# A decoder layer on eight cores: the first supertile's groups ahead of the second x tiles, and identity products in TensorE's waits

### What is the reference?

```python
# x (16, 2048, 1024), mem (16, 256, 1024), one layer
h = rms_norm(x, pre_norm_g)
a_u, a_v, sq, sk, sv, mq, z = split(h @ w_in, [512, 512, 256, 128, 128, 256, 1024])
# A: chunks of 128 tokens, 4 channel groups x 128
vg = layer_norm_per_group(gelu(a_v)) * v_norm_g + v_norm_b
sv_ = einsum('gts,bnsgc->bntgc', tril(w_spatial), vg) + b_spatial
y_a = gelu(a_u) * sv_
# B: window of 128, 4 q heads on 2 kv heads x 64, relative bias and sinks
p = exp(logits + bias - m);  y_b = (p / (sum(p) + exp(sink - m))) @ v
# C: 4 heads x 64 over 256 memory tokens
mk, mv = split(rms_norm(mem, mem_norm_g) @ w_mem_kv, 2)
y_c = softmax(mq @ mk.T * 64 ** -0.5) @ mv
y = concat([y_a, y_b, y_c]) * silu(z)
out = x + rms_norm(y @ w_out, post_norm_g)
```

### What was edited?

Supertile 0's 22 groups all run ahead of the second x tiles; the memory tiles become tiles 4 to 7 of the ring and the second x tiles 8 to 11. Memory keys and values, the first exponentials, the transposes of the second x tiles and six groups of supertile 1 follow, and all logits of supertile 0's memory attention and window tile 1 now stand ahead of the loop. The memory tiles go on GpSimd's queue between pieces of W_in. The constants on SyncE's queue wait for the seventh scaled tile, two masks are loaded once and broadcast, and b_spatial comes broadcast by DMA instead of by a product. The memory keys use other PSUM banks, and memT shares memory with E instead of Em. A new function, stay_busy, multiplies the identity by itself (128 x 512) into a bank that nothing reads: 20 of them ahead of and between the first transposes, ten in each of two late steps, and six in the tail. One small Gelu at the start loads ScalarE's table. The order of VectorE follows; its diff is cut.

```diff
-PRO = ([(0, j) for j in (0, 1, 2, 3, 5) + G_U] + [(1, j) for j in (0, 1, 2, 3, 5)] + [(0, j) for j in G_V]
-       + [(0, j) for j in (7, 14, 15, 16, 17, 18, 19, 20, 21)] + [(1, 4)])
+PRO = ([(0, j) for j in (0, 1, 2, 3, 5) + G_U + G_V + (7,) + G_Z[4:8] + G_Z[0:4]] + [(1, j) for j in (0, 1, 2, 3, 5, 4)])
...
     def tensor(q):
+        def stay_busy(o, count):
+            for _ in range(count):
+                q.matmul(out=o[:].rearrange("p (a b) -> p a b", a=4), lhsT=ident_bf[:],
+                         rhs=ident_bf[:].unsqueeze(1).to_broadcast([P, 4, P]), start=True, stop=True)
...
         q.wait_ge(v_ident, 1)
+        stay_busy(bk[B_D], 8)
         for ja in range(4):
             transposes(ja)
-        for j in (0, 1, 2, 3, 5):
+            stay_busy(bk[B_D], (5, 3, 1, 3)[ja])
+        for j in (0, 1, 2, 3, 5) + G_U + G_V:
             project(0, j)
-        project(0, G_U[0])
-        project(0, G_U[1])
         transposes(4)
-        project(0, G_U[2])
+        project(0, G_SV)
         transposes(5)
-        project(0, G_U[3])
+        for c in range(4, 8):
+            project(0, G_Z[c])
         transposes(6)
+        project(0, G_Z[0])
         transposes(7)
-        for j in (0, 1, 2, 3, 5):
-            project(1, j)
-        for j in G_V:
-            project(0, j)
-        project(0, G_SV)
-        project(0, G_Z[4])
-        project(0, G_Z[5])
+        for c in range(1, 4):
+            project(0, G_Z[c])
+        mem_kv(0)
+        window_logits(0)
+        mem_kv(1)
+        spatial_bias()
+        mem_logits(0, 0)
         transposes(8)
+        mem_logits(0, 1)
         transposes(9)
-        project(0, G_Z[6])
+        mem_logits(0, 2)
         transposes(10)
-        project(0, G_Z[7])
         transposes(11)
-        mem_kv(0)
-        mem_kv(1)
-        project(0, G_Z[0])
-        project(0, G_Z[1])
-        window_logits(0)
-        project(0, G_Z[2])
-        mem_logits(0, 0)
-        project(0, G_Z[3])
-        mem_logits(0, 1)
-        spatial_bias()
+        project(1, 0)
+        mem_logits(0, 3)
+        project(1, 1)
+        window_logits(1)
+        project(1, 2)
+        project(1, 3)
+        project(1, 5)
         project(1, G_V[0])
...
             if len(g) > 3:
                 project(*g[3])
+            if w1 is not None:
+                q.wait_ge(a_lg, lg_sw(w1, 0) + 1)
+                stay_busy(bk[B_LG + lg_sw(w1, 0) % 2], 4)
             y_transposes(n)
+            if w1 is not None:
+                stay_busy(bk[B_LG + lg_sw(w1, 0) % 2], 6)
...
             out_project(k, 0)
+            if k == LAST + 1:
+                stay_busy(bk[B_LG + lg_sw(NT - 1, 0) % 2], 6)
...
     def scalar(q):
...
+        q.wait_ge(g_mh, 1)
+        q.activation(out=warm[:], in_=mhalf[:], func=AF.Gelu_apprx_tanh)
...
         mem_k(0)
-        mem_k(1)
-        project(0, G_Z[0])
-        project(0, G_Z[1])
         q.wait_ge(d_ebias, 16)
         q.activation(out=EBT[:], in_=EBT[:], func=AF.Exp).then_inc(a_const, 1)
         q.wait_ge(d_sinks, 16)
         q.activation(out=esink[:], in_=esink[:], func=AF.Exp).then_inc(a_const, 1)
-        window_exp(0, 0)
-        window_exp(0, 1)
+        for kv in range(2):
+            window_exp(0, kv)
+        mem_k(1)
         mem_exp(0, 0)
+        square(8)
         mem_exp(0, 1)
-        project(0, G_Z[2])
-        project(0, G_Z[3])
+        square(9)
+        mem_exp(0, 2)
+        square(10)
+        square(11)
+        project(1, 0)
+        mem_exp(0, 3)
+        project(1, 1)
+        for kv in range(2):
+            window_exp(1, kv)
+        project(1, 2)
+        project(1, 3)
+        project(1, 5)
         project(1, G_V[0])
...
     def gpsimd(q):
...
         load_win(2)
-        for n in range(4, 8):
-            load_x(q, n)
         load_win(3)
-        load_win(4)
         for i in range(3):
             q.memset(Vaug[i][:], 1.0)
...
+        load_win(4)
+        for i in range(2):
+            load_xa(q, 4 + i, mem_d[i * P:(i + 1) * P, :])
         load_win(5)
-        for ja in range(4, 8):
-            rms(ja)
+        for i in range(2, 4):
+            load_xa(q, 4 + i, mem_d[i * P:(i + 1) * P, :])
+        load_win(6)
         q.dma_start(out=wmem_bf[:].rearrange("p k c -> p (k c)"), in_=wmem_d).then_inc(d_wmem, 16)
-        load_win(6)
-        for n in range(4):
-            rstd(n)
+        rstd(0)
+        rms(4)
+        rstd(1)
+        rms(5)
+        load_x(q, 4)
+        load_x(q, 5)
+        rstd(2)
+        rstd(3)
+        rms(6)
+        rms(7)
+        load_x(q, 6)
+        load_x(q, 7)
         for ja in range(8, 12):
             rms(ja)
```

More of the change, by code:

```diff
@@ L58, in seq_x @@
 def seq_x(n):
-    return n if n < 8 else n + 4
+    return n if n < 4 else n + 4
 def lg_sw(n, kv):
@@ L68, in lg_sw @@
     if n == 1:
-        return 6 + kv
+        return 10 + kv
     return 12 + 4 * (n - 2) + kv - (2 if n >= NT - 2 else 0)
@@ L76, in lg_mem @@
     if s == 0:
-        return 2 + i if i < 4 else 4 + i
+        return 2 + i
     k = 4 * (s - 1) + i // 2
@@ L105, in build_program @@
     wsT_d = din("wsT", [P, 512])
-    cmask_d = din("cmask", [P, 512])
-    bsrow_d = din("bsrow", [1, 512])
+    cmask_d = din("cmask", [P, P])
+    bsb_d = din("bsb", [P, 512])
     ebias_d = din("ebias", [P, 1024])
-    emask_d = din("emask", [P, 1024])
+    emask_d = din("emask", [P, 256])
     sinks_d = din("sinks", [P, 4])
@@ L138, in build_program @@
     junk = sb("junk", [P, D], BF16)
+    warm = sb("warm", [P, 4])
     ssA = ring("ssA", [P, 1], F32, 4)
@@ L157, in build_program @@
     E0 = ring("E0", [P, 512], F32, 2)
-    E = ring("E", [P, 512], BF16, 8)
+    E = sb("E", [P, 8, 512], BF16)
     Em = [sb("Em0", [P, 4, 2, 512], BF16), wmem_bf[:].rearrange("p (h m) c -> p h m c", h=4)]
@@ L171, in build_program @@
     wsT_f = xd[0][:, 0:512]
-    cmask_f = xd[0][:, 512:1024]
+    cmask_f = xd[0][:, 512:640]
+    emask_f = xd[0][:, 640:896]
     wsm = xd[1][:, 0:512]
@@ L175, in build_program @@
     ones_f = xd[1][:, 640:768]
-    bsrow = tO[0:1, 0:512]
-    memT = Em[0][:].rearrange("p h m c -> p (h m) c")
+    bsb = tO[:, 0:512]
+    memT = E[:]
     bk = [nc.alloc_psum_tensor(f"bk{i}", [P, 512], F32) for i in range(8)]
@@ L194, in build_program @@
     d_ident, d_gpre, d_gmem, d_gpost, d_vgcol = sem("d_ident"), sem("d_gpre"), sem("d_gmem"), sem("d_gpost"), sem("d_vgcol")
-    d_sinks, d_ebias, d_emask = sem("d_sinks"), sem("d_ebias"), [sem("d_emask0"), sem("d_emask1")]
-    d_wsT, d_cmask, d_vbcol, d_bsrow = sem("d_wsT"), sem("d_cmask"), sem("d_vbcol"), sem("d_bsrow")
+    d_sinks, d_ebias, d_emask = sem("d_sinks"), sem("d_ebias"), sem("d_emask")
+    d_wsT, d_cmask, d_vbcol, d_bsb = sem("d_wsT"), sem("d_cmask"), sem("d_vbcol"), sem("d_bsb")
     p_tr, p_pj, p_mkv, p_lg = sem("p_tr"), sem("p_pj"), sem("p_mkv"), sem("p_lg")
@@ L206, in build_program @@
         sem("v_sp"), sem("v_E"), sem("v_den"), sem("v_rden"), sem("v_pvs"), sem("v_rdm"), sem("v_pvm"), sem("v_ctr"))
-    v_o, v_fin, v_ident, v_wsm, v_wsT, v_bias, v_bias1, v_ebt = (
-        sem("v_o"), sem("v_fin"), sem("v_ident"), sem("v_wsm"), sem("v_wsT"), sem("v_bias"), sem("v_bias1"), sem("v_ebt"))
+    v_o, v_fin, v_ident, v_wsm, v_wsT, v_bias, v_ebt = (
+        sem("v_o"), sem("v_fin"), sem("v_ident"), sem("v_wsm"), sem("v_wsT"), sem("v_bias"), sem("v_ebt"))
+    g_mh = sem("g_mh")
     g_ms, g_ra, g_rr, g_va, g_rs, g_ya, g_s2, g_r2, g_ones = (
@@ L220, in xa_tile @@
     def xa_tile(ja):
-        if 4 <= ja < 8:
-            return xa[ja % 4], d_xw[ja % 4], 16
-        return xa[ja % 4], d_xa[ja % 4], 16 * (ja // 4 + (1 if ja < 4 else 0))
+        if 4 <= ja < 12:
+            return xa[ja % 4], d_xw[ja % 4], 16 * (ja // 4)
+        return xa[ja % 4], d_xa[ja % 4], 16 * (ja // 4 - 1 if ja >= 12 else 1)
     def load_xa(q, ja, src):
@@ L264, in load_residual @@
                 q.wait_ge(v_bias, 1)
+                q.wait_ge(v_ebt, 2)
             q.dma_start(out=xd[n % 2][:], in_=x_d[n * P:(n + 1) * P, :]).then_inc(d_xd[n % 2], 16)
@@ L272, in sync @@
         q.dma_start(out=gmem[:], in_=gmem_d).then_inc(d_gmem, 16)
-        for i in range(4):
-            load_xa(q, 8 + i, mem_d[i * P:(i + 1) * P, :])
+        q.wait_ge(v_xs, 7)
         q.dma_start(out=wsT_f, in_=wsT_d).then_inc(d_wsT, 16)
         q.dma_start(out=cmask_f, in_=cmask_d).then_inc(d_cmask, 16)
-        q.dma_start(out=bsrow, in_=bsrow_d).then_inc(d_bsrow, 16)
-        q.dma_start(out=vbcol[:], in_=vbcol_d).then_inc(d_vbcol, 16)
+        q.dma_start(out=emask_f, in_=emask_d).then_inc(d_emask, 16)
         q.dma_start(out=EBT[:], in_=ebias_d).then_inc(d_ebias, 16)
         q.dma_start(out=esink[:], in_=sinks_d).then_inc(d_sinks, 16)
-        for h in range(2):
-            q.dma_start(out=tA[h][:], in_=emask_d[:, h * 512:(h + 1) * 512]).then_inc(d_emask[h], 16)
+        q.dma_start(out=bsb, in_=bsb_d).then_inc(d_bsb, 16)
+        q.dma_start(out=vbcol[:], in_=vbcol_d).then_inc(d_vbcol, 16)
         load_x(q, 8)
```

(145 more changed lines are left out.)

### What does the profiler show before the change?

One profiled execution on the slowest core, in us unless ns is written; L12 is line 12 of the kernel. 1 busy time (PEld: TensorE's weight loads), 2 busy tenths in 40 slices (PEclk: granted clock), 3 DMA queues, 4 the chain that ended last, 5 costly groups with the idle time before them and its releaser, 6 DMA issues.

```text
span 550.2 us, 11750 instructions; the slowest of 8 cores (547.0 to 550.2 us)
## 1 busy us (share of the span) xinstructions
PE 502.4 (91%) x3224; PEld 245.2 (45%) x3224; DVE 356.1 (65%) x990; ACT 337.1 (61%) x578; POOL 158.8 (29%) x257
## 2 busy tenths in 40 slices
PE   1788798898999999999999999999999999998874
PEld 1344363443454444544454445444454445443331
DVE  2341743567656876688557855687668857776685
ACT  4152615677567767776677756786678755685522
POOL 3630610223313421234223431342123412332131
PEclk9999979799999999999999999999999999998999
DMA  7999994341654444445542574344434342222234
GB/s 184 155 244 214 220 228 100 97 128 43 172 103 114 134 135 135 116 135 136 134 134 61 123 175 104 97 136 134 135 117 135 96 95 78 79 77 77 78 120 187
DMA packets 43121, 71.09 MB, mean 129 GB/s; under 512 B 27953, under 2 KB 28081, under 8 KB 42162
## 3 DMA queue, kind: packets, MB, share of 16 engines
q1 hardware_dynamic: 41042, 59.34, 38.2%
q0 software_dynamic: 2016, 11.01, 11.0%
HBM read 56.18 MB, written 16.78 MB: 133 GB/s over the span
## 4 chain that ended last, share of the span: by engine, by line
PE 71%; DVE 8%; issue 7%; ACT 5%; DMA 4%; POOL 3%; SPq 1%; DVEq 0%; POOLq 0%; ACTq 0%
PE bk L325 34%; PE bk L493 16%; PE bk L332 8%; PE bk L341 3%; PE bk L419 2%; DMA sb_gpost<-gpost 2%; DVE sb_vhat L812 2%; DVE sb_xs L770 1%; ACT sb_junk L596 1%; POOL sb_rs L1039 1%; DMA sb_xa<-x 1%; DVE sb_tO L886 1%; PE bk L462 1%; PE bk L408 1%; PE bk L471 1%
## 5 line engine op out<-in xcount | busy, mean ns | idle before, releaser
L325 PE MATMUL bk<-sb_hT,sb_win_bf 128*128 128x512 bf16 x1088 | 260.4, 385 | 4.0 <-DVE sb_hT L780 3.2
L325 PEld LDWEIGHTS bk<-sb_hT,sb_win_bf 128*128 128x128 bf16 x1088 | 101.0, 99 | 113.3 <-issue 14.1
L493 PE MATMUL bk<-sb_wout_bf,sb_yT 128*128 128x512 bf16 x512 | 121.8, 381 | 7.4 <-DVE sb_tO L886 5.5
L1047 POOL TENSOR_TENSOR sb_yT<-sb_tA,sb_gu 128x512 bf16<-128x512 f32 x32 | 50.2, 1570 | 91.8 <-DVE sb_tA L831 80.5
L493 PEld LDWEIGHTS bk<-sb_wout_bf,sb_yT 128*128 128x128 bf16 x512 | 47.2, 98 | 66.2 <-issue 15.8
L886 DVE TENSOR_TENSOR sb_tO<-bk,sb_gpost 128x512 f32<-128x512 f32 x64 | 43.9, 686 | 45.2 <-ACT sb_junk L675 43.0
L675 ACT ACTIVATE sb_junk<-bk 128x512 bf16<-128x512 f32 x64 | 38.2, 597 | 52.8 <-PE bk L493 49.6
L332 PE MATMUL bk<-sb_win_bf,sb_hT 128*128 128x512 bf16 x256 | 60.1, 380 | 0.0
L892 DVE SCALAR_TENSOR_TENSOR sb_xd<-sb_tO,sb_r,sb_xd 128x1024 f32<-128x1024 f32 x32 | 41.1, 1284 | 13.9 <-POOL sb_r L1059 10.7
L841 DVE TENSOR_TENSOR sb_E<-sb_E,sb_EBT 128x512 bf16<-128x512 f32 (+1 forms) x64 | 44.8, 741 | 0.1
L831 DVE SCALAR_TENSOR_TENSOR sb_tA<-bk,sb_vgcol,sb_biasA 128x128 f32<-128x128 f32 x128 | 36.0, 343 | 7.4 <-PE bk L431 7.4
(11 more groups left out here) (85 smaller groups left out, 586.5 us busy)
## 6 DMA issues: line engine op xcount, KB each, us to landing
sb_xd<-x SPq DMA_DIRECT2D x32, 512.0 KB, 4.1
out<-sb_xd SPq DMA_DIRECT2D x32, 512.0 KB, 2.9
sb_xa<-x SPq DMA_DIRECT2D x28, 512.0 KB, 5.0
sb_win_bf<-win POOLq DMA_DIRECT2D x4, 1024.0 KB, 27.0
sb_xa<-x POOLq DMA_DIRECT2D x4, 512.0 KB, 16.2
sb_xa<-mem SPq DMA_DIRECT2D x4, 512.0 KB, 18.5
sb_wout_bf<-wout POOLq DMA_DIRECT2D x2, 1024.0 KB, 17.3
sb_wmem_bf<-wmem POOLq DMA_DIRECT2D x1, 1024.0 KB, 23.2
```

The lines of the kernel that those rows point to most:

```text
L325: r = q.matmul(out=o[:], lhsT=win_cols(k, col, P), rhs=hT[s % 2][:, k, :], start=(k == 0), stop=(k == 7))
L493: r = q.matmul(out=o[:], lhsT=yT[n % 3][:, k, :], rhs=wout_bf[half][:, k, :], start=(k == 0), stop=(k == 7))
L1047: q.tensor_tensor(out=yT[n % 3][:, 0:4, :], in0=tA[n % 2][:].rearrange("p (g c) -> p g c", g=4), in1=gu[s % 2][:, :, t * P:(t + 1) * P], o ...
```

### What were the times without the change?

| | |
|---|---|
| time, median of 3 runs | 551.75 us (550.69 to 552.11) |
| the profiled execution: its time, its span | 551.76 us, 550.2 us |
| TensorE products | 502.4 us busy, 91% of the span |
| VectorE | 356.1 us, 65% |
| ScalarE | 337.1 us, 61% |
| GpSimd | 158.8 us, 29% |

### Did it help?

Slower: a run takes 3.1% more time than it did.

| | before | after |
|---|---|---|
| time, median | 551.93 us | 568.94 us |
| ratio to before | | 1.0311 (95% interval 1.029 to 1.0332) |
| span of the profiled execution's slowest core | 550.2 us | 567.3 us |

The kernel is 17 us slower. In some executions two or four cores run at a lower granted clock (0.95 or less over the span, against 0.96 to 0.99) and end 15 us or more later; the ratios leave these out, and since experiments 3 and 4 had no others (580 to 583 us and 571 to 572 us), the mean span of the cores at full clock is compared too. That mean is 564.6 us for the changed kernel and 548.1 us for the kernel before.

What follows compares the result with a forecast made beforehand. TensorE was taken as full once its loop runs, so prologue savings reach the end. 16.3 us removed plus 1 us at the tail minus 9 us coming back gave about 8.5 us: 543.3 us, between 536 and 549 us.

Steps and rivals of the forecast that it cites:

- The second x tiles: Prologue: squares follow first exponentials; copies and scalings chain about 8 us against 3 us of transposes and logits, costing 5 us.
- The way to the other side: Prologue: second x chain behind the exponentials idles TensorE 12 us more than counted, clock falls, about 554 us; slower 0.07.
- 16.3 + 1 - 9: Whole kernel: 16.3 us removed ahead of the loop, 1 us at the tail, 9 us coming back; given as about 8.5 us.
- The start: TensorE's first 56 products: 14.23 us, about 1.6 us over seven groups at 1.8 us; identity products may warm the clock.
- The memory tiles: Prologue: waits of 3.38 and 0.73 us, then eight products at half speed; about 6.5 us to be removed.
- W_in: Last Z groups: 7.9 MB of loads ahead land at some 56 us, TensorE asks at 52 us; 4 us of waiting.
- The gain that stayed away: Whole kernel: net gain of about 8.5 us, to 543.3 us; chance of faster 0.87.
- The copied groups: Beside the exponentials: copied groups fill a wait of 2.73 us and the slow group behind it, 4.4 us gained.
- The tail: Tail: products taking 2.80 us instead of 1.83 us would run warm, about 1 us gained.

Runs made afterwards that it cites:

- experiments 3 and 4: 3: changed kernel plus 64 identity products around the second x tiles' transposes, mean core 560.4 us; 4: changed kernel, squares ahead of exponentials and memsets held back, 548.9 us.

### Why was the prediction wrong?

**The second x tiles: the step that failed.** 543.3 us were forecast and 568.9 us measured. The prediction took the copies and scalings of the second x tiles for a chain of 8 us, against 3 us of transposes and logits, and charged 5 us of idle TensorE. It read VectorE alone. In the new order each tile's square stands on ScalarE behind the memory exponentials, those wait for logits, and TensorE issues these logits only behind the transposes of the tile before. So the tiles go around one ring through all four engines, three laps of about 6.1 us (the fourth tile goes with the third), and TensorE waits 16.5 us in all between 84 and 106 us. With the four squares moved ahead of the exponentials, and nothing else, these waits fell to 4.4 us, and the time's ratio to the kernel before fell from 1.0311 to 1.0059: the ring is 13.9 us of the 17 us, the main cause of the outcome. The 4.4 us that were left come near the 5 us charged, so the term was sized for an order without the ring. That the granted clock fell to 0.50 in those waits made the ring longer, by about 4 us (the mean core went from 564.6 to 560.4 us with identity products in the waits, while the tiles stayed 5.5 us apart); it did not make the ring.

**The way to the other side.** The prediction had named this chain with a falling clock as the strongest way to a slower kernel: 12 us of idle TensorE more than counted, 554 us, with a chance of 0.07 for slower. 16.5 - 5 = 11.5 us were measured, so the size was right. The time was too low because it left all other gains in the sum, and the chance too small: the two orders in the diff, read against each other, show the ring. (Two sums are off a little and decide nothing: 16.3 + 1 - 9 is 8.3 and not 8.5 us, and 12 us on top of 543.3 us is 555 and not 554 us.)

**The start: 1.6 us counted as gained, 3.5 us lost.** The identity products ahead of the first groups were to warm TensorE's clock. They do in part: with GpSimd's memsets held back, the first 40 products took about 8.8 us on six of the eight cores, 1.76 us a group, and 9.50 and 10.48 us on the other two, against 10.8 us in the kernel before. But the change had taken four loads out of GpSimd's queue, and each of them waited for a scaled tile; without them the memsets ran beside VectorE's fourth scaling, which took 3.68 us instead of 0.74 us, TensorE waited 3.87 us for it, its clock fell to 0.50, and the first group began at 22.8 us instead of 19.2 us. Held back, they gave the mean core 3.4 us. The Trainium skill ("SBUF — State Buffer", section "Who interferes with whom") says that a tensor_scalar of VectorE can take the port pair that it shares with GpSimd, that whichever of the two issues first has the pair, and that the other fully blocks. The trace agrees in size: on all eight cores the scaling ended 0.5 to 0.6 us after the last memset (3.67 to 4.01 us). It does not agree on who waits: the scaling had started 0.44 us before the first memset, and the memsets took no longer than elsewhere (1.56 us for the first three, 1.54 us when held back).

**The memory tiles: 6.5 us counted as gained.** Their waits moved instead of going: 4.26 us and 2.29 us, with slow products behind them (9.00 us for four groups, 3.12 us for one). The third tile's square stood behind three groups of Z on ScalarE, the second's behind a Gelu that waited for VectorE:

```profile
49.48 0.60 ACT L620 ACTIVATE sb_gv<-bk 128x512 f32<-128x512 f32 x1 [4.98 <-DVE sb_vhat L830]
49.97 1.05 ACT L607 ACTIVATE sb_junk<-sb_xa 128x1024 bf16<-128x1024 f32 x1
```

With the ring and the memsets out of the way and three of these squares moved earlier, the two waits were 2.26 and 0.24 us, but the mean core gained only about 1.3 us.

**W_in: 4 us of waiting counted, at the last Z groups.** The prediction let the last piece of W_in land at about 56 us and TensorE ask for it at 52 us. The landing was nearly right, 58.4 us on the slowest core, but TensorE came to that piece's first group only at 66.8 us, and in the changed kernel no core waits for W_in. The repairs brought waits out, in another place: 1.3 us with the memsets held back, and 2.8 to 4.5 us a core with the memsets, the squares and the constants all moved, most of it by 32 us at the first groups, at most 1.4 us at the last Z groups. That these waits come to 3.6 us on average, near the 4 us counted, is luck.

**The gain that stayed away.** With those repairs together the kernel takes what it took before, ratio 1.0 (0.9987 to 1.0013), and not 8.5 us less. Three things are left on its slowest core: 3.65 us of waits for W_in, 2.25 us at the second memory tile, and 4.4 us around the second x tiles. The DMA share is 1.0 from 20 to 60 us in either order, what the memory tiles' squares gained came back in part as waits for the constants, and what the constants gained as waits for W_in. That the loads set a floor under every such order is not shown. The old order had five groups of supertile 1 to run on the pieces already landed while the rest came in; the new one needs all of W_in before it uses any piece twice. This last reading follows from the two orders and was not tried by itself.

**The copied groups: 4.4 us counted, about 3.2 us measured.** Groups beside the first exponentials were to fill a wait of TensorE. The lag behind the kernel before shrank from 21.9 us at supertile 1's first V group (95.26 us before, 117.19 us after) to 18.7 us at GpSimd's gate of the second token tile (121.39 and 140.06 us). The wait is gone and the group behind it takes 1.95 us instead of 3.60 us; two new waits of 1.24 and 1.72 us took part of it back.

**The tail: 1 us counted, 1.6 us measured.** The lag shrank from 18.6 to 17.0 us over the last tiles, and the output product that took 2.80 us took 1.89 us. Right in size and place.

### What carries over to other kernels?

When the orders of two engines are changed together, follow one item around all engines in both orders: if its step on one engine stands behind a result that needs the item before it to be finished on another, the items run one at a time, and the price is the lap (here about 6.1 us, three times), not the busy time of one engine. A load queue that waits for other engines can be what keeps unrelated work apart in time, so look at what comes forward when it is moved. And where the DMA engines are full, test each expected gain against the landing of the data that the moved work needs.

### What did the runs show of the hardware?

- VectorE's 128x1024 scaling took 3.67 to 4.01 us beside GpSimd's memsets and 0.74 us away from them; GpSimd's DMA issues beside it (15.15 to 16.36 us) left it at 0.74 us.
- Products of the identity in TensorE's waits held the granted clock up: the eight transposes behind 18 of them took 0.61 us, against 1.01 us behind an idle wait of 4.5 us. Twenty such products around the first transposes did not: a wait of 3.87 us opened among them, and the granted clock was 0.50 from 20 to 24 us. With that wait gone six of the eight cores ran their first groups at the higher clock (about 1.76 us a group) and two of them partly did not.
